# Mixture-of-experts layer: the last expert's rows combined on TensorE instead of through memory, and the row store moved ahead of the row fetch

## The diff under test

The table `expert_rows` now holds 31 experts; choices that fall on expert 31 get gate 0 in the fetched sums and a row index inside the table. Expert 31's result is copied by ScalarE into `Y` and stays there. VectorE builds for each of its three slot groups a matrix token x slot with the token's gate where the token sits in that slot (`LAST_SRC`, repeated four times along the slots); TensorE transposes it, ScalarE copies it out (`LAST_AT`). Then 24 products on 32 partitions each add `Y` by `LAST_AT` onto the bias sums. The bias products are cut in the same way into 8 products on 32 partitions, each partition quarter writing its own banks, so `GATE_T` and `B2` are laid out in four quarters. In the loop GpSimd issues the store of expert e, then the fetch for e+3, then waits for both. The first 11 fetches at the end wait for the store of expert 30; from the twelfth on they also wait for the 12 transposes. The fetched rows lie in other buffers. The fetch for a round 33, whose rows were not used, is gone.

```diff
+                with pool.Fori(0, EXPERTS - 2) as e:
+                    store(j, e)
                     gather(j, e + 3)
-                    store(j, e)
-                store(j, EXPERTS - 1)
-
+                    stored(j, e)
+                    gathered(j, e + 3)
                 pool.wait_ge(rows_ready, j + 1)
+                store(j, EXPERTS - 2)
+                pool.wait_ge(aT_sb, j * EXPERTS + (EXPERTS + 1))
+                stored(j, EXPERTS - 2)
+                pool.sem_inc(idx_used, 1)
                 pool.sem_inc(pool_turn, 1)
                 for i in range(NT * TOP_K):
+                    if i == 11:
+                        pool.wait_ge(mix_mm, j * MIXED + GROUPS)
+                        pool.sem_inc(pool_turn, 1)
                     if i == 14:
                         pool.wait_ge(sum_ready, j * NT + 1)
-                        pool.wait_ge(mix_mm, j * (NT + KD) + 1)
                         pool.sem_inc(pool_turn, 1)
...
                 expert(j, EXPERTS - 1)
+                act.wait_ge(w2_free, (j * EXPERTS + EXPERTS - 1) * (QT4 * KD) + 2 * QT4 * KD)
+                act.wait_ge(y_free, (j * EXPERTS + EXPERTS - 1) + 1)
+                act.activation(Y, psum[:, 3 * T:3 * T + GROUPS * 256].rearrange("p (s n) -> p s n", s=GROUPS), ACT.Copy).then_inc(ye_sb, 1)
+                for s in range(GROUPS):
+                    act.wait_ge(mix_mm, j * MIXED + (s + 1))
+                    act.activation(LAST_AT[s], bank[5 + s][:, :], ACT.Copy).then_inc(last_sb, 1)
...
-                take_rows(j, EXPERTS - 1)
-
+
+                for t in range(NT):
+                    ins = dve.scalar_tensor_tensor(out=LAST_GATE[:, t, :], in0=const("iota", GROUPS), scalar=SLOT_GROUP[:, t, EXPERTS - 1:EXPERTS],
+                                                   in1=GATE[:, t, EXPERTS - 1:EXPERTS].to_broadcast([P, GROUPS]), op0=ALU.is_equal, op1=ALU.mult)
+                ins.then_inc(choice_chain, 1)
+                dve.wait_ge(choice_chain, j * CHOICE_LINKS + 10)
+                for s in range(GROUPS):
+                    for t in range(NT):
+                        ins = dve.tensor_scalar(LAST_SRC[s][:, t, :].rearrange("p (q i) -> p q i", q=QT4),
+                                                const("iota", SG)[:, None, :].to_broadcast([P, QT4, SG]),
+                                                SLOT_IN[:, t, EXPERTS - 1:EXPERTS], LAST_GATE[:, t, s:s + 1], ALU.is_equal, ALU.mult)
+                ins.then_inc(oh_ready, 1)
...
-                pe.wait_ge(moe_in, 32)
+                pe.wait_ge(moe_in, 16 + 16 * QT4)
+                pe.wait_ge(oh_ready, j * MARKS + MARKS)
+                for s in range(GROUPS):
+                    for t in range(NT):
+                        ins = pe.transpose(bank[5 + s][:, t * P:(t + 1) * P], LAST_SRC[s][:, t, :], ident)
+                    ins.then_inc(mix_mm, 1)
                 pe.wait_ge(ye_sb, j * EXPERTS + (EXPERTS + 1))
-                for m in range(KD):
-                    mm(bank[m][:, :], B2[:, m * P:(m + 1) * P], GATE_T, start=True, stop=True)
+                pe.wait_ge(last_sb, j * GROUPS + GROUPS)
+                for half in range(2):
+                    for q in range(QT4):
+                        qp = slice(q * SG, (q + 1) * SG)
+                        mm(bank[2 * q + half][:, :], B2[qp, half * P:(half + 1) * P], GATE_T[qp, :], start=True, stop=True, skip_group_check=True)
+                for s in range(GROUPS):
+                    for half in range(2):
+                        for q in range(QT4):
+                            qp = slice(q * SG, (q + 1) * SG)
+                            ins = mm(bank[2 * q + half][:, :], Y[qp, s, half * P:(half + 1) * P], LAST_AT[s][qp, :], start=False, stop=True,
+                                     skip_group_check=True)
+                ins.then_inc(y_free, 1)
```

More of the change, by code:

```diff
@@ L337, in program @@
         on_ready = sem("on_ready")
+        last_sb = sem("last_sb")
         dve_chain, act_chain = sem("dve_chain"), sem("act_chain")
@@ L427, in program @@
         h2_d = nc.dram_tensor("h2_rows", (T, D), F32).ap()
-        y_d = nc.dram_tensor("expert_rows", (EXPERTS * CAP, D), F32).ap()
+        y_d = nc.dram_tensor("expert_rows", ((EXPERTS - 1) * CAP, D), F32).ap()
         XR = A(0, 2)[:, 0:GROUPS * 256].rearrange("p (g n) -> p g n", g=GROUPS)
@@ L447, in program @@
         picks = A(27).rearrange("p (i e) -> p i e", e=EXPERTS)
-        GATE_T = A(26)[0:EXPERTS, :]
+        GATE_T = A(26)
+        LAST_SRC = [A(i).rearrange("p (t n) -> p t n", t=NT) for i in (24, 25, 27)]
+        LAST_GATE = small[:, 96:96 + NT * GROUPS].rearrange("p (t s) -> p t s", t=NT)
+        LAST_AT = [A(14), A(15), hflat[:, 5 * T:6 * T]]
         logits_T = A(27)[:, 0:P]
@@ L452, in program @@
         B1 = B1_ALL.rearrange("p (i n) -> p i n", i=2)
-        B2 = hflat[0:EXPERTS, 4 * T:6 * T]
-        YR = [A(i, 2) for i in (14, 16, 18, 20, 0, 2, 4, 6, 8, 10, 12, 22, 24, 30, 14, 16)]
+        B2 = hflat[:, 4 * T:4 * T + 256]
+        YR = [A(16, 2), A(18, 2), A(20, 2), A(30, 2), hflat[:, 2 * T:4 * T], hflat[:, 6 * T:8 * T]]
+        YR += [A(i, 2) for i in (0, 2, 4, 6, 8, 22, 24, 10)] + [A(18, 2), A(20, 2)]
+        MIXED = GROUPS + NT + KD
         router_w = A(31)[:, 0:KD * EXPERTS].rearrange("p (k n) -> p k n", k=KD)
@@ L470, in program @@
         TURNS = EXPERTS + 1
+        MARKS = LOOKS + 1
         top_idx = sb("top_idx", [P, NT, 8], U32)
@@ L728, in _ @@
             sp.wait_ge(lin_ready, 1)
-            sp.dma_start(B2, a["exp_b2"][0]).then_inc(moe_in, 16)
+            for q in range(QT4):
+                sp.dma_start(B2[q * EXPERTS:(q + 1) * EXPERTS, :], a["exp_b2"][0][:, q * 256:(q + 1) * 256]).then_inc(moe_in, 16)
             sp.wait_ge(npass_ready, 1)
@@ L810, in gather, with gathered @@
                         .then_inc(rows_in, 16)
-                pool.wait_ge(rows_in, (j * LOOKS + n) * (16 * GROUPS) + 16 * GROUPS)
+            def gathered(j, n):
+                pool.wait_ge(rows_in, (j * TURNS + n) * (16 * GROUPS) + 16 * GROUPS)
                 pool.sem_inc(idx_used, 1)
@@ L819, in store, with stored @@
                     pool.dma_start(dst, Y[q * SG:(q + 1) * SG]).then_inc(y_out, 16)
-                pool.wait_ge(y_out, j * (16 * QT4 * EXPERTS) + e * (16 * QT4) + 16 * QT4)
+            def stored(j, e):
+                pool.wait_ge(y_out, j * (16 * QT4 * (EXPERTS - 1)) + e * (16 * QT4) + 16 * QT4)
                 pool.sem_inc(y_free, 1)
@@ L825, in _ @@
                     gather(j, n)
-                with pool.Fori(0, EXPERTS - 1) as e:
+                    gathered(j, n)
+                with pool.Fori(0, EXPERTS - 2) as e:
+                    store(j, e)
                     gather(j, e + 3)
-                    store(j, e)
-                store(j, EXPERTS - 1)
+                    stored(j, e)
+                    gathered(j, e + 3)
                 pool.wait_ge(rows_ready, j + 1)
+                store(j, EXPERTS - 2)
+                pool.wait_ge(aT_sb, j * EXPERTS + (EXPERTS + 1))
+                stored(j, EXPERTS - 2)
+                pool.sem_inc(idx_used, 1)
                 pool.sem_inc(pool_turn, 1)
                 for i in range(NT * TOP_K):
+                    if i == 11:
+                        pool.wait_ge(mix_mm, j * MIXED + GROUPS)
+                        pool.sem_inc(pool_turn, 1)
                     if i == 14:
                         pool.wait_ge(sum_ready, j * NT + 1)
-                        pool.wait_ge(mix_mm, j * (NT + KD) + 1)
                         pool.sem_inc(pool_turn, 1)
@@ L1055, in _ @@
             act.wait_ge(filled, plan.at["gateT",] + 1)
-            act.activation(GATE_T, bank[b][0:EXPERTS, :], ACT.Copy).then_inc(evac[b], 1)
+            act.activation(GATE_T, bank[b][:, :], ACT.Copy).then_inc(evac[b], 1)
             act.wait_ge(npass_ready, 1)
@@ L1078, in _ @@
                     act.activation(square2[:, k, :], xT[:, k, :], ACT.Square).then_inc(sq2_ready, 1)
-                act.wait_ge(mix_mm, j * (NT + KD) + (NT + KD))
+                act.wait_ge(mix_mm, j * MIXED + MIXED)
             act.wait_ge(x2_ready, 1)
@@ L1787, in _ @@
             LINKS = 4
-            CHOICE_LINKS = 8 + NT * (TOP_K - 1)
+            CHOICE_LINKS = 10 + NT * (TOP_K - 1)
             def bias_arrived(j, e):
@@ L1814, in turn_rows @@
             def turn_rows(j, n):
-                dve.wait_ge(rows_in, (j * LOOKS + n) * (16 * GROUPS) + 16 * GROUPS)
+                dve.wait_ge(rows_in, (j * TURNS + n) * (16 * GROUPS) + 16 * GROUPS)
                 dve.wait_ge(w1_free, (j * EXPERTS + n) * (QT4 * KD) + QT4 * KD)
@@ L1879, in _ @@
                 dve.wait_ge(choice_chain, j * CHOICE_LINKS + 5)
+                dve.tensor_scalar(by_tile(GTMP[:, 16:32]), TOPF[:, :, 0:TOP_K], EXPERTS - 2.0, float(CAP), ALU.min, ALU.mult)
                 dve.tensor_scalar(choice_in, choice_at, 0.0, float(CAP - 1), ALU.max, ALU.min).then_inc(choice_chain, 1)
```

(36 more changed lines are left out.)

## The computation

```python
def moe_ffn(h, router_w, router_b, w1, b1, w2, b2):
    logits = xt.astype(jnp.float32) @ router_w.astype(jnp.float32) + router_b.astype(jnp.float32)
    top_logit, top_idx = lax.top_k(logits, TOP_K)
    top_gate = jax.nn.softmax(top_logit, axis=-1)
    ...
    def expert_block(args):
        tok, gate, e = args
        xb = xt[tok]
        hid = xb @ w1[e] + b1[e]
        glu = jnp.minimum(hid[:, :D_FF_EXPERT], SWIGLU_LIMIT)
        lin = jnp.clip(hid[:, D_FF_EXPERT:], -SWIGLU_LIMIT, SWIGLU_LIMIT)
        act = glu * jax.nn.sigmoid(SWIGLU_ALPHA * glu) * (lin + 1.0)
        return (act @ w2[e] + b2[e]) * gate[:, None]
    ...
    out = jax.ops.segment_sum(y.reshape(n_rows, d), row_tok, num_segments=n_tok)
```

## The kernel as it stood

| what | before |
|---|---|
| median of 3 runs | 2566.38 us |
| the profiled execution | 2565.81 us, span 2564.1 us |
| TensorE matmul busy | 2436.4 us (95%) |
| VectorE busy | 1082.9 us (42%) |
| ScalarE busy | 404.1 us (16%) |
| GpSimd busy | 202.8 us (8%) |
| mean granted TensorE clock | 0.973 |
| chain that ended last | PE 91%, DVE 3%, DMA 2%, ACT 2% |

### Its profile

One profiled execution on the slowest core, in us unless ns is written; L12 is line 12 of the kernel. 1 busy time (PEld: TensorE's weight loads), 2 busy tenths in 40 slices (PEclk: granted clock), 3 DMA queues, 4 the chain that ended last, 5 costly groups with the idle time before them and its releaser, 6 DMA issues.

```text
span 2564.1 us, 49388 instructions
## 1 busy us (share of the span) xinstructions
PE 2436.4 (95%) x20418; PEld 1417.9 (55%) x20418; DVE 1082.9 (42%) x2217; ACT 404.1 (16%) x840; POOL 202.8 (8%) x256
## 2 busy tenths in 40 slices
PE   5999999896999999999999999789999998999999
PEld 2444678642344433434343343476745677888888
DVE  5563545413433333333333333466246444555551
ACT  2411233312000000000000000011234301111100
POOL 0000000000111111111111111300000000000000
PEclk9999999897999999999999999799999999999999
DMA  7433000107999999999999999551021122322221
GB/s 278 164 109 121 2 2 1 68 1 309 406 421 422 421 421 422 421 420 422 420 420 421 421 421 385 216 176 67 34 98 34 38 94 66 99 66 66 91 69 55
DMA packets 143760, 550.47 MB, mean 215 GB/s; under 512 B 16936, under 2 KB 52852, under 8 KB 94256
## 3 DMA queue, kind: packets, MB, share of 16 engines
q1 hardware_dynamic: 127104, 515.22, 50.7%
q0 software_dynamic: 13984, 31.53, 3.4%
q10 hardware_dynamic: 2576, 2.36, 0.3%
HBM read 537.25 MB, written 16.78 MB: 216 GB/s over the span
## 4 chain that ended last, share of the span: by engine, by line
PE 91%; DVE 3%; DMA 2%; ACT 2%; issue 1%; POOL 1%; SPq 0%; POOLq 0%; DVEq 0%; ACTq 0%
PE psum L2730 26%; PE psum L2746 13%; PE psum L2314 12%; PE psum L3065 10%; PE psum L3094 5%; PE psum L2835 4%; PE psum L2966 2%; PE psum L2651 2%; PE psum L2803 2%; PE psum L2474 2%; PE psum L3035 2%; DMA ring<-in_ada_w 1%; PE psum L2920 1%; PE psum L2619 1%; PE psum L2931 1%
## 5 line engine op out<-in xcount | busy, mean ns | idle before, releaser
L2730 PE MATMUL psum<-ring,arena 128*32 128x512 f32 x6144 | 669.2, 595 | 10.1 <-DVE arena L1817 6.7
L2730 PEld LDWEIGHTS psum<-ring,arena 128*32 128x32 f32 x6144 | 197.5, 110 | 453.5 <-issue 452.9
L2746 PE MATMUL psum<-ring,arena 128*32 128x256 f32 x6144 | 339.1, 380 | 2.1 <-DVE arena L1851 2.1
L2746 PEld LDWEIGHTS psum<-ring,arena 128*32 128x32 f32 x6144 | 201.3, 110 | 147.1 <-issue 22.3
L1817 DVE STREAM_TRANSPOSE arena<-arena 128x768 f32<-128x768 f32 x33 | 32.3, 978 | 514.0 <-PE psum L2730 514.0
L2314 PE MATMUL psum<-hT,ring 128*128 128x512 f32 x496 | 224.4, 609 | 3.5 <-ACT hT L878 3.5
L808 POOL DMA_INDIRECT arena<-h_rows,small x102 | 107.8, 1057 | 1263.6 <-issue 654.3
L2314 PEld LDWEIGHTS psum<-hT,ring 128*128 128x128 f32 x496 | 95.2, 195 | 120.5 <-issue 118.7
L3065 PE MATMUL psum<-ring 128*128 128x256 f32 x704 | 159.1, 380 | 0.5 <-ACT arena L864 0.5
L1068 ACT ACTIVATE arena<-arena 128x768 f32<-128x768 f32 x32 | 27.0, 843 | 824.5 <-DVE arena L1837 824.5
L3065 PEld LDWEIGHTS psum<-ring 128*128 128x128 f32 x704 | 134.0, 190 | 18.8 <-ACT arena L864 0.9
(11 more groups left out here) (436 smaller groups left out, 2828.4 us busy)
## 6 DMA issues: line engine op xcount, KB each, us to landing
ring<-in_exp_w SPq DMA_DIRECT2D x384, 1024.0 KB, 11.9
ring<-in_w_in SPq DMA_DIRECT2D x15, 2048.0 KB, 7.7
ring<-in_ada_w SPq DMA_DIRECT2D x12, 2048.0 KB, 7.9
ring<-in_w_ffn_in SPq DMA_DIRECT2D x22, 1024.0 KB, 7.5
expert_rows<-arena POOLq DMA_DIRECT2D x128, 96.0 KB, 5.8
ring<-in_w_ffn_out SPq DMA_DIRECT2D x8, 1408.0 KB, 7.2
ring<-in_w_out SPq DMA_DIRECT2D x2, 2048.0 KB, 7.7
ring<-in_w_o SPq DMA_DIRECT2D x2, 2048.0 KB, 7.7
```

What stands on the lines that cost most here:

```text
L2730: ins = mm(bank[s][q * SG:(q + 1) * SG, :], XG[:, k, s * SG:(s + 1) * SG], w[:, q], start=(k == 0), stop=(k == KD - 1))
L2746: ins = mm(bank[3 + s // 2][q * SG:(q + 1) * SG, (s % 2) * 256:(s % 2 + 1) * 256], aT2k[:, s, k // 2, k % 2, :], w2_slot(k)[:, q * 256:(q ...
```

## Timing with the edit

Run time went down by 0.59%.

| what | before | after |
|---|---|---|
| median of 9 runs each | 2568.71 us | 2552.65 us |
| the profiled execution | 2565.81 us, span 2564.1 us | 2548.55 us, span 2546.9 us |
| TensorE matmul busy | 2436.4 us | 2430.2 us |
| VectorE busy | 1082.9 us | 1086.0 us |
| ScalarE busy | 404.1 us | 406.7 us |

The ratio after to before is 0.9941, with a 95% interval of 0.9926 to 0.9955: the kernel is 0.6% faster, 16 us by the medians, 12 to 19 us by the interval. One of the nine executions of the changed kernel ran at a mean granted clock of 0.579 and took 4137.51 us; the ratio leaves it out.

The account below looks back on a forecast made before the run. TensorE was taken to bound the loop (gain zero), and the store, fetches and sums the path after it. Fetches 15.2 us earlier less 1 us of stalls gave about 14 us: 2552 us, range 2549 to 2561.

Parts of the forecast that it names:

- The path that it named: After the expert loop: last expert's copy, its store, that store's landing, 16 row fetches, gated sums on VectorE, identity products.
- the loop gains nothing: Inside the expert loop TensorE sets the pace, so store ahead of fetch was counted as zero for the 31 rounds.
- The early store: After the loop: fetches wait only for expert 30's store, which should start at about 1617.4, its copy running at 1616.42.
- The advance of the first fetch: After the loop: fetches start at 1622.3 instead of 1637.52, 15.2 us earlier, with 4.92 us from store to first fetch.
- The distance from the fetches to the sums: After the loop: VectorE's sums follow the first fetch at the old distance, 10.02 us, so near 1632.3.
- The allowance of 1 us: After the loop: 1 us taken off the gain for small stalls of TensorE's added work against the sums.
- The new products are hidden: TensorE after expert 31: 64 narrow instructions take about 8 to 14 us, ending by 1648, ahead of the last sums.
- The danger named beforehand: TensorE after expert 31: partition groups do not overlap, 41 us at 0.64 us each, about 2580 us; chance of slower 0.06.
- The forecast of 14 us: Whole gain, after the loop: 15.2 us from earlier fetches less 1 us for stalls, about 14 us; chance of faster 0.84.

## Review

### Why the prediction was right

The prediction was 2552 us, and 2552.65 us was measured, with a ratio to the kernel before of 0.9941 (0.9926 to 0.9955). The path that it named was the right one; that the number came out within 1 us is partly luck, as its errors cancelled (below) and the kernel before itself had a median of 2568.71 us in these runs, where the prediction set out from 2566.38. The main cause of the gain is that the 16 row fetches after the expert loop no longer wait for the last expert's result and its store. Counted from the start of expert 30's copy, the first fetch came after 7.01 us instead of 21.10, and the last products of the combination, which release the rest of the program, after 37.14 us instead of 51.19. With only the last expert's store and the wait for it put back, and all the new TensorE work kept, the kernel took 2567.08 us, a ratio of 1.0003 (0.9993 to 1.0013) to before: all of the gain was gone.

Point by point:

- **That the loop gains nothing was right.** The prediction said that TensorE sets the pace of the rounds and nothing there waits for stores or fetches. From expert 1 to the copy of expert 30 the loop took 949.13 us before and 949.12 after, and the new order alone, with the last expert stored as before, took 2564.87 us, a ratio of 0.9991 (0.9981 to 1.0001).
- **The early store was taken for granted, and what brings it about was missing from the sum.** The prediction counted the new order only inside the rounds, as zero, and then took for granted that the store of expert 30 would start right after its copy. In the old kernel that store waited behind a fetch whose rows nothing uses, and the change removed this wait twice over: it put the store first and left the unused fetch out. With the last expert combined on TensorE but the old order and the unused fetch put back, the store started 9.96 us after the start of its copy instead of 1.63, the last products came 7.4 us later in the trace, and the kernel took 2557.54 us, 8.9 us less than before instead of 16. Which of the two alone would do is not shown; by the code either would. The order alone, with the last expert stored and fetched, gained nothing.
- **The advance of the first fetch was 1 us too large.** Forecast 15.2 us, measured 14.09. The store started 1.63 us after its copy's start (about 1.0 was reckoned) and took 5.38 us to the first fetch (4.92 was reckoned from the old store).
- **The distance from the fetches to the sums held nearly.** Forecast 10.02 us, measured 9.43. The Trainium skill, "Perfetto Trace Analysis", section "DMA Instruction — SWDGE (GPSIMD)", says that the end the profiler shows for such a transfer is the end of descriptor generation and not of the data's movement. The trace agrees: the fourth fetch shows 0.94 us on GpSimd from 1624.36 on, while VectorE, which needs the first four, started only at 1629.92, 5.56 us after that fetch began.
- **The allowance of 1 us came true only as a sum.** The prediction took it off for stalls of TensorE against the sums. From the first sum to the last products it took 20.70 us, where before took 20.07, so 0.6 us were lost there, and VectorE was the one that stalled: 1.60 us for the rows of the second token tile, where its two waits of before were 0.65 and 0.52. The fetch that ended that wait took 6.99 us to land. So the 14.05 us are 15.2 less 1.1 at the first fetch, plus 0.6 on the way to the sums, less 0.6 in the sums: small errors that cancelled.
- **The new products are hidden, as forecast.** The 64 narrow instructions were reckoned at 8 to 14 us; they ran from 1628.60 to 1635.75, 7.15 us, and ended 15 us ahead of the last products. They did hold up the first token tile by about 1 us (its sum was done at 1634.73, its products started at 1635.68), but the end waits for the last tile. Without the 24 products that add the rows the kernel took 2551.32 us, ratio 0.9941, the same. The danger named beforehand, that the partition groups would run one after another at 0.64 us each and cost 41 us, did not come about. The 0.64 us also mixed two clocks: the old bias products followed one another 0.43 us apart in their first 4 us, at a granted clock of 0.97, and about 0.86 us apart after that, at 0.50. The Trainium skill, "TensorEngine Tiling (Array Packing)", section "Theoretical Speedup", gives a speedup of up to 4 times for a dimension of 32 or less. The trace agrees: against 0.43 us from one to the next on one partition group, the 64 instructions on four groups took 0.11 us each, at a granted clock of 1.00.

The two profiled executions differ by 17.2 us, and 2.94 of that lie ahead of the copy of expert 30: the same 192 instructions of expert 1 took 22.50 us in one and 20.81 in the other, and 1.24 us lay ahead of them. A further 1.7 us is expert 31's second product, 12.25 us before and 10.57 after. Both vary between executions of the same code: the kernel without the row products, which is the changed kernel up to there, showed 22.50 and 12.25 us. The forecast of 14 us was worked out from the trace of before with the longer product in it, and it met 14.05 us in a stretch that owes 1.7 us to it; that too is luck. What the change itself takes away is rather about 12.4 us by the traces, an estimate; the interval from the runs, 12 to 19 us, allows both.

### What to carry to other kernels

When a pipeline ends in a step that needs all results back from memory, look at which result comes last: if that one can be combined where it lies, the fetch of all the others can start while it is still being computed, and here 64 narrow TensorE instructions in place of 16 cost nothing beside it. Then check what the new last store waits for in its own queue: a fetch ahead of it that nothing uses took 7.4 us of the gain by the trace, and about 5 us by the ratios. A part of a change that is worth nothing alone may matter beside the other part, so price the two together and apart.

### What the runs showed of the hardware

- **Products on 32 partitions ran four at a time.** The groups of TensorE by shape in the changed kernel, between 1626 and 1636 us (xcount, busy us, mean ns):

```profile
L2819 PE MATMUL psum<-arena 32*128 32x512 f32 x32 | 3.6, 587 | 0.0
L2814 PE MATMUL psum<-arena,hT 32*128 32x512 f32 x16 | 2.0, 614 | 1.0 <-ACT hT L1100 1.0
```

  Each instruction shows 587 to 614 ns, but 32 of them fill only 3.6 us, 0.11 us each, as they lie over each other. They use four partition quarters, each writing PSUM banks of its own. The old bias products used a single quarter (32*128 as well); 16 of them took 10.24 us, 0.43 us from one to the next at first. The rows of their two parts in before, then of all 64 new ones (the stretch and its length, busy us and instructions of TensorE, of its weight loads, of VectorE, ScalarE and GpSimd, granted clock, DMA share, GB/s):

```profile
1632.09:1636.15 4.06, 4.06 (x9) 1.74 (x10) 0.00 (x0) 0.00 (x0) 2.15 (x4) 0.97 0.42 97
1636.15:1642.33 6.18, 6.18 (x8) 1.99 (x6) 0.00 (x0) 0.00 (x0) 3.88 (x4) 0.50 0.45 128
```

```profile
1628.60:1635.75 7.15, 7.15 (x65) 3.25 (x65) 4.71 (x4) 0.00 (x0) 5.42 (x6) 1.00 0.98 370
```

  The old ones began at nearly the upper level of the clock, 2.4 GHz, 0.43 us apart, and ended at the lower, 1.2 GHz, about 0.86 us apart; their mean of 0.64 us mixes the two. At the upper level it is 0.43 us each on one quarter against 0.11 on four.

- **A higher granted clock behind the loop did not make the kernel faster.** With the last expert's store put back and all the new TensorE work kept, the granted clock was 0.77 over the 23 us that begin 14 us after the start of expert 30's copy, where before it was 0.62 over the same part. The kernel took 2567.08 us all the same, ratio 1.0003, since the path behind that expert's product runs over its store, the fetches and VectorE.

- **The same product took 12.25 or 10.57 us.** What the clock is worth on the path is seen at expert 31's second product, 192 instructions, each time after an idle 2.13 us: 12.25 us in three kernels, with a granted clock of 0.88 over the 14 us from the start of expert 30's copy, and 10.57 us in three others, with 1.00. Two of these six kernels, the changed one and the one without the row products, have the same code up to there, so the clock fell in some executions and not in others; why stays open.
